# Squares of the final norm by half block, and the place of VectorE's flag read

## The edit

`moe_done` and the memset that set it are gone. ScalarE squares each quarter of the residual, waiting for `resid_added` only, and leaves the sums in `half_ssq`; the factor 1/D goes into the square, as a scale of D to the power -0.5 on its input. GpSimd adds the two halves and the epsilon. VectorE reads the flag between its last `wide_low` and `wide_hid` of the last expert, and branches on the register behind the residual updates.

```diff
--- before.py
+++ after.py
@@ -159,6 +159,7 @@
         most = sb("most", [P, 1], F32, ffn)
         spill = sb("spill", [P, 1], I32, ffn)
         earlier = sb("earlier", [P, TB, EXPERTS, EXPERTS], F32, ffn)
+        half_ssq = sb("half_ssq", [P, TB, 2], F32, ffn)
         ffn.close()
         late = ExitStack()
         sb("late_fill", [P, UNIT], F32, late)
@@ -273,7 +274,6 @@
         y_high_done = sem("y_high_done")
         y_low_done = sem("y_low_done")
         scattered = sem("scattered")
-        moe_done = sem("moe_done")
         stored = sem("stored")
 
 
@@ -680,7 +680,14 @@
             pool.wait_ge(spill_done, 1)
             with pool.If(pool.value_load(spill[0:1, 0:1], min_val=0, max_val=1) > 0):
                 experts(1)
-            scale_of(2 * DEPTH + 1)
+            for t in range(TB):
+                times = 2 * TB * DEPTH + t + 1
+                pool.wait_ge(squares, 2 * TB * DEPTH + 3 + t)
+                pool.tensor_scalar(ssq[:, t:t + 1], half_ssq[:, t, 0:1], half_ssq[:, t, 1:2], EPS, ALU.add, ALU.add
+                                   ).then_inc(pool_chain, 1)
+                pool.wait_ge(pool_chain, times)
+                pool.tensor_tensor(rstd[:, t:t + 1], ssq[:, t:t + 1], half_power[:, t:t + 1], ALU.pow
+                                   ).then_inc(scale_ready, 1)
 
 
 
@@ -1048,9 +1055,12 @@
             act.wait_ge(spill_done, 1)
             with act.If(act.value_load(spill[0:1, 0:1], min_val=0, max_val=1) > 0):
                 experts(1)
-            act.wait_ge(moe_done, 1)
-            for t in range(TB):
-                sum_squares(2 * DEPTH + 1, t)
+                act.wait_ge(resid_added, 8)
+            for m, (half, t, _) in enumerate(SCATTER):
+                hs = slice(half * HALF, (half + 1) * HALF)
+                act.wait_ge(resid_added, m + 1)
+                act.activation(rows[:, t, hs], resid[:, t, hs], ACT.Square, scale=D ** -0.5,
+                               accum_out=half_ssq[:, t, half:half + 1]).then_inc(squares, 1)
 
 
 
@@ -1531,6 +1541,9 @@
                             slots_of(e + 1, n + 1)
                     if last:
                         wide_low(n, base, FFN_UNITS - 1)
+                        if not number:
+                            dve.wait_ge(spill_done, 1)
+                            more = dve.value_load(spill[0:1, 0:1], min_val=0, max_val=1)
                         wide_hid(512, step0 + WIDE)
                         for half in range(2):
                             hs = slice(half * HALF, (half + 1) * HALF)
@@ -1540,7 +1553,7 @@
                         dve.wait_ge(sums_loaded, 32 * (number + 1))
                         for m in range(4):
                             resid_part(e, m)
-                        return
+                        return more if not number else None
                     low_x(n + 1)
                     wide_low(n + 1, after, -1)
                     wide_hid(512, step0 + WIDE)
@@ -1578,14 +1591,13 @@
                 first_wide(n0, unit0)
                 with dve.Fori(0, EXPERTS - 1) as e:
                     expert(e, e + n0, unit0 + e * FFN_UNITS, False)
-                expert(EXPERTS - 1, n0 + EXPERTS - 1, unit0 + (EXPERTS - 1) * FFN_UNITS, True)
+                return expert(EXPERTS - 1, n0 + EXPERTS - 1, unit0 + (EXPERTS - 1) * FFN_UNITS, True)
 
             if slots < P:
                 chain(dve.memset(take[:, :, :].bitcast(F32), 0.0))
-            experts(0)
-            with dve.If(dve.value_load(spill[0:1, 0:1], min_val=0, max_val=1) > 0):
+            more = experts(0)
+            with dve.If(more > 0):
                 experts(1)
-            dve.memset(most[:, :], 0.0).then_inc(moe_done, 1)
             for t in range(TB):
                 norm(2 * DEPTH + 1, 7, t)
```

## The computation

```python
def _rmsnorm(x, g):
    xf = x.astype(jnp.float32)
    y = xf * lax.rsqrt(jnp.mean(xf * xf, axis=-1, keepdims=True) + EPS)
    return (y * g.astype(jnp.float32)).astype(x.dtype)

def _swiglu(u, w_gate, w_up, w_down):
    hid = jax.nn.silu(jnp.einsum('bsd,df->bsf', u, w_gate)) * jnp.einsum('bsd,df->bsf', u, w_up)
    return jnp.einsum('bsf,fd->bsd', hid, w_down)

def _moe(u, router_w, w_gate, w_up, w_down):
    top_val, top_idx = lax.top_k(jnp.einsum('bsd,de->bse', u, router_w), TOP_K)
    ...
    y = combine[..., 0:1] * _swiglu(u, w_gate[0], w_up[0], w_down[0])
    for e in range(1, N_EXPERTS):
        y = y + combine[..., e:e + 1] * _swiglu(u, w_gate[e], w_up[e], w_down[e])
    return y

def reference(x, ...):
    h = x
    for layer in range(DEPTH):
        u = _rmsnorm(h, mix_norm[layer])
        h = h + _token_mixer(u, ...)
        u = _rmsnorm(h, ffn_norm[layer])
        if layer % 2 == 0:
            h = h + _swiglu(u, ...)
        else:
            h = h + _moe(u, ...)
    return _rmsnorm(h, final_norm)
```

## The kernel as it stood

| | before |
|---|---|
| median of 3 runs | 1278.85 us (1277.97 to 1279.62) |
| profiled execution, own time | 1277.87 us |
| its span | 1276.0 us |
| TensorE matmul busy | 1233.9 us (97%) |
| VectorE busy | 959.8 us (75%) |
| ScalarE busy | 803.2 us (63%) |
| GpSimd busy | 101.6 us (8%) |
| chain that ended last | TensorE 91%, VectorE 5%, ScalarE 2% |

### Its profile

The page is one execution under the profiler, slowest core; times in us unless marked ns, Lnnn a source line. Parts: engine busy times, 40 slices in busy tenths (PEclk is TensorE's granted clock), DMA queues, the critical chain, the costliest instruction groups (busy, mean ns, idle before and its releaser), DMA issues.

```text
span 1276.0 us, 17179 instructions
## 1 busy us (share of the span) xinstructions
PE 1233.9 (97%) x6242; PEld 1044.5 (82%) x6242; DVE 959.8 (75%) x865; ACT 803.2 (63%) x709; POOL 101.6 (8%) x126
## 2 busy tenths in 40 slices
PE   8998899999899989999999999999999999999995
PEld 7998778888689968888888888888888888888884
DVE  4756654454555476889989988988989988988885
ACT  4375344334436544777777777777777777777773
POOL 5111100000020102000000000000000000000000
PEclk9999999999999989999999999999999999999998
DMA  9743255567544315999999999999999999999960
GB/s 318 251 126 99 83 182 188 178 194 263 165 149 136 125 57 187 396 388 393 382 389 387 365 390 388 370 389 377 367 389 380 373 389 373 372 389 372 380 243 35
DMA packets 184559, 362.95 MB, mean 284 GB/s; under 512 B 9540, under 2 KB 64836, under 8 KB 184516
## 3 DMA queue, kind: packets, MB, share of 16 engines
q1 hardware_dynamic: 180340, 347.18, 75.7%
q0 software_dynamic: 4176, 15.21, 3.9%
HBM read 354.49 MB, written 7.86 MB: 284 GB/s over the span
## 4 chain that ended last, share of the span: by engine, by line
PE 91%; DVE 5%; ACT 2%; issue 1%; DMA 1%; POOL 1%; POOLq 0%; DVEq 0%; ACTq 0%
PE psum L1619 28%; PE psum L1621 28%; PE psum L1620 27%; PE psum L1950 1%; DVE w_low L1062 1%; PE psum L1646 1%; PE psum L1749 1%; ACT w_high L695 1%; DMA gain<-in_mix_norm 1%; PE psum L1602 1%; DVE rows L1073 1%; PE psum L1971 0%; ACT rows L709 0%; PE psum L1858 0%; POOL ssq L555 0%
## 5 line engine op out<-in xcount | busy, mean ns | idle before, releaser
L1062 DVE TENSOR_TENSOR w_low<-raw,w_high 128x2048 fp32r<-128x2048 f32 x281 | 644.0, 2293 | 157.0 <-ACT w_high L695 156.9
L695 ACT ACTIVATE w_high<-raw 128x2048 fp32r<-128x2048 f32 x281 | 538.9, 1918 | 174.5 <-PE psum L1621 174.2
L1619 PE MATMUL psum<-w_high,act_high 128*128 128x512 f32 x1008 | 401.3, 398 | 3.7 <-DVE act_low L1080 3.3
L1621 PE MATMUL psum<-w_high,act_low 128*128 128x512 f32 x1008 | 394.9, 392 | 0.0
L1620 PE MATMUL psum<-w_low,act_high 128*128 128x512 f32 x1008 | 394.4, 391 | 0.0
L1619 PEld LDWEIGHTS psum<-w_high,act_high 128*128 128x128 f32 x1008 | 190.4, 189 | 41.8 <-DVE act_low L1080 3.8
L1621 PEld LDWEIGHTS psum<-w_high,act_low 128*128 128x128 f32 x1008 | 190.4, 189 | 41.0
L1620 PEld LDWEIGHTS psum<-w_low,act_high 128*128 128x128 f32 x1008 | 190.7, 189 | 37.9
L1619 PE MATMUL psum<-w_high,hid_high 128*128 128x512 f32 x440 | 172.0, 391 | 3.5 <-DVE hid_low L1496 2.0
L1621 PE MATMUL psum<-w_high,hid_low 128*128 128x512 f32 x440 | 171.4, 390 | 0.0
L1620 PE MATMUL psum<-w_low,hid_high 128*128 128x512 f32 x440 | 171.2, 389 | 0.0
(11 more groups left out here) (232 smaller groups left out, 925.3 us busy)
## 6 DMA issues: line engine op xcount, KB each, us to landing
raw<-in_moe_w_gate SPq DMA_DIRECT2D x72, 1024.0 KB, 8.7
raw<-in_moe_w_up SPq DMA_DIRECT2D x72, 1024.0 KB, 9.5
raw<-in_moe_w_down SPq DMA_DIRECT2D x70, 1024.0 KB, 9.1
raw<-in_w_in SPq DMA_DIRECT2D x24, 1024.0 KB, 8.9
raw_more<-in_moe_w_down SPq DMA_DIRECT2D x18, 1024.0 KB, 8.8
raw<-in_dense_w_gate SPq DMA_DIRECT2D x22, 512.0 KB, 4.0
raw<-in_dense_w_up SPq DMA_DIRECT2D x22, 512.0 KB, 5.0
raw<-in_dense_w_down SPq DMA_DIRECT2D x11, 1024.0 KB, 4.9
```

The lines of the kernel that those rows point to most:

```text
L695: act.activation(w_high[:, split, :], raw_of(slot), ACT.Copy).then_inc(high_done, 1)
L1062: dve.tensor_tensor(w_low[:, split, :], raw_of(slot), w_high[:, split, :].bitcast(F32), ALU.subtract).then_inc(low_done, 1)
L1619: pe.matmul(dst, lhs_high, rhs_high, start=first, stop=False)
L1621: return pe.matmul(dst, lhs_low, rhs_high, start=False, stop=last)
```

## Measured

The edit hardly moved the run time (-0.28%).

The change made the kernel 0.28% faster. Over eight runs of each, the median went from 1279.26 us (1277.12 to 1280.49) to 1275.35 us (1273.25 to 1277.78); the ratio is 0.9972, with a 95% interval of 0.9963 to 0.9981, so some 3.6 us (2.4 to 4.7). Gains in us are worked out from such ratios throughout; the medians differ by a little more, 3.9 us here.

A forecast was written before the change was run, and what follows sets the result against it. The prediction took one serial chain at the kernel's end, with the squares waiting about 3 us behind VectorE's branch, as the bound. Starting GpSimd's second block 2.45 us earlier gave 1278.85 - 2.45 = 1276.4 us, range 1274.9 to 1278.2.

The forecast's parts named there:

- The bound: At the kernel's end, TensorE has finished and one chain runs alone, from VectorE's flag read to the second norm's end at 1272.89.
- ScalarE's branch: Ahead of the squares, at 1261.3: if it too pays about 3 us, ScalarE is ready at 1264.3.
- The size of the squares: ScalarE's half-block squares in the tail take 0.6 us each, the third ending at 1266.1 and the fourth at 1266.7.
- GpSimd's start on the second block: In the tail, 1.21 us after the third square's end, at 1267.3, which is 2.45 us earlier.
- The rest of the tail: From GpSimd's second block on, all stays as it was, its 1.19 us sum still overlapping VectorE's first norm.
- The flag read: Between last w_low and hid_low, sequencer work of 0.55 us and 0.3 us more costs nothing under a 2.29 us w_low.
- VectorE's branch in the new order: Behind the residual updates, it begins up to 0.9 us sooner, ready about 1266.5, ahead of the first norm at 1267.3.
- The sum: For the whole kernel, 1278.85 - 2.45 = 1276.4 us, almost on the 0.2% line.
- The forecast's last clause: At the squares: if ScalarE's code is there early, the gain nears 3.5 us; no separate chance given.

## Looking back

### Why the time fell by 3.6 us, and why the forecast of 2.45 us was short

The main cause: ScalarE's squares no longer stand behind VectorE's branch. That branch keeps VectorE from its next instruction for 2.9 us. The tail is the stretch from VectorE's first operation on the last expert's result (the first y_low) to the end of the second norm. With the flag read and the branch left out of the kernel before, it fell from 13.12 to 10.57 us. With the squares by half block and their new waits alone it fell to 10.16 us and the time by 0.2%; the earlier flag read alone brought 12.29 us and 0.06% of the time, which is not clear of nothing; both together 9.72 us and 0.28%. The two tails don't add up (2.96 + 0.83 against 3.40 us). On top of the new waits the earlier read let the first norm start 0.98 us sooner against the first y_low (6.70 us behind it instead of 7.68), but the norm then met GpSimd's second scale, and the second norm started 1.74 us behind the first instead of following at once (1.20 us). That gave 0.54 us back and left 0.44.

Point by point:

- The bound. The forecast took the end of the kernel to be one serial chain with TensorE done, and the wait in it to be VectorE's branch. Right: the last 3.1 us behind the second norm are the same in both traces, and the tail's 3.40 us account for the gain of 3.6 us (2.4 to 4.7).
- ScalarE's branch. The forecast said "if it too pays about 3 us, it is ready at 1264.3", and built the sum on that. This step failed. In the changed kernel the first square started 3.17 us behind the first y_low, right at the end of the first update, which is 1262.94 on the clock of the trace before, 1.4 us sooner than forecast. A small copy put directly behind ScalarE's branch started 0.5 us after it, so what set the first square was the residual update and not the branch. A cost seen on VectorE was carried over to another engine without a row of that engine; ScalarE had waited for the memset in the trace of before, so its branch could not be read there.
- The size of the squares. Forecast 0.6 us each, measured 0.66 us apart. Near enough, and of no weight: with whole-block squares released by the updates the tail was 9.74 us.
- GpSimd's start on the second block. Forecast 1.21 us behind the end of the first block's last square, measured 1269.28 - (1267.38 + 0.63) = 1.27 us. The number held by luck, since it measured something else. In the kernel before, GpSimd was done with the first block at 1269.58 and waited for ScalarE's second square of 1.04 us, whose sum was read out by 1269.68. In the changed kernel the fourth square was read out by 1268.76, and GpSimd, busy with the first block until 1269.18, came to the second one at 1269.28.
- The rest of the tail. Forecast to stay as it was, 1.85 us from GpSimd's second sum to the second norm; measured 2.05 us. The overlap stayed but fell on another operation: the sum ran free in 0.30 us, and the scale behind it took 1.63 us beside the first norm. The Trainium skill, page "GPSIMD Engine Reference", section "Specifications", says that GpSimd's interfaces to the on-chip memory are shared with VectorE and contend with VectorE instructions that have two inputs there. The trace agrees: the norm reads `resid` and `gain`, and the scale that began 0.07 us behind it took 1.63 us, against 0.56 us where it had begun first.
- The flag read. Forecast to cost nothing under VectorE's last pass over the weights (w_low). Right: 8.04 us from the start of that w_low to the first y_low in both traces.
- VectorE's branch in the new order. Forecast to be past by 1266.5 and so ahead of the first norm. The time was right, 1269.59 in the new trace being 1266.47 on the clock of the trace before. The order failed as a consequence of the second point: with the squares sooner, the first scale was ready at 1269.18, and the norm waited for the branch until 1269.59.
- The sum. GpSimd's second sum came 3.60 us sooner against the first y_low instead of 2.45 (1.4 us from ScalarE's branch, less 0.2 for the larger squares and 0.06 behind them), and 0.20 us of that was lost in the overlap: 3.40 us. The forecast's last clause, that the gain nears 3.5 us if ScalarE's code is there early, is the case that came. The median of 1275.35 us lies in the range of 1274.9 to 1278.2, and the 1 us by which the sum was short is what put the result beyond 0.2%, a line that the forecast of 2.45 us (0.19%) stood on.

Why the branches differ so much, 2.9 us on VectorE and 0.5 us on ScalarE, is settled in part. In the kernel before, a packet of instructions moved 1.0 us behind the end of each branch. Without VectorE's branch its packet and the one after it were gone, and the packet behind ScalarE's branch stayed. The Trainium skill, page "Runtime: NRT & Kernel Launch", section "Instruction fetch mechanics", says that a taken branch whose target isn't among the code pages at hand has to fetch it by DMA before it goes on. VectorE agrees with that: its packet moved at about 1265.4 and its next instruction ran at 1267.40. ScalarE's copy ran 0.6 us ahead of the packet behind its branch, so it did not wait for that packet, which fits a target that was already at hand. Why one target was at hand and the other not stays open, as no run varied the distance of a jump, and the packet itself, through at 1266.0, leaves 1.4 us of VectorE's wait without a name.

### What to carry to other kernels

Release work from the event that it needs, not from a flag that another engine sets behind a branch: a branch over a large block cost VectorE 2.9 us here, and whatever stood behind it paid that too. Price each engine's branch by that engine's own trace, as one cost 2.9 us and another 0.5. Once the release is right, look at what comes next before cutting the work finer: halving the squares moved the tail by 0.02 us, since the first norm still waited for the branch.

### What the runs showed of the hardware

- A flag read from on-chip memory took VectorE's queue 0.55 us and ran under the operation in progress, at no cost to the next one.
- GpSimd's one-column operations of 0.3 and 0.6 us took 1.39 and 1.63 us when they began 0.07 us behind the start of a VectorE norm with two inputs in on-chip memory; one of 0.2 us that began 0.15 us behind it took 1.19 us. The scale of 1.63 us, and another of 1.40 us that began 0.31 us behind its norm, both ended 0.41 us behind the norm's end. A scale that began 0.07 us ahead of the norm took its 0.56 us, and one sum that began 0.04 us behind it took its 0.19 us, so the order of the starts alone does not decide.
- Where the first norm began 0.13 us later, the tail ended 0.41 us sooner, 9.31 against 9.72 us; where it began 0.38 us sooner, nothing was gained, 9.73 us. Each is one trace.
- A packet of instructions moved about 1 us behind the end of the branches of VectorE and of ScalarE (1.0 to 1.2 us in the traces of the kernel before and the changed one); VectorE's next instruction came 2.9 us behind its branch, ScalarE's 0.5 us.
